# Products that nothing reads, in TensorE's waits ahead of x's turning and in the routing

### What does this kernel compute?

```python
h = rmsnorm(x, g_pre_mix[l]) * (1.0 + scale1) + shift1
z = h @ w_in[l] + b_in[l]
...                                       # attention and gMLP branches, merged
y = merged @ w_out[l] + b_out[l]
x = x + gate1 * rmsnorm(y, g_post_mix[l])

h = rmsnorm(x, g_pre_ffn[l]) * (1.0 + scale2) + shift2
logits = (xt @ w_router).astype(jnp.float32) + b_router.astype(jnp.float32)
top_vals, top_idx = lax.top_k(logits, TOP_K)          # 4 of 32 experts for each token
gates = jax.nn.softmax(top_vals, axis=-1)
...                                       # assignments grouped by expert
hb = xb @ w1[e] + b1[e]
act = g * jax.nn.sigmoid(SWIGLU_ALPHA * g) * (lin + 1.0)
return act @ w2[e] + b2[e]
```

### Which lines change?

TensorE issues additional products whose results nothing reads. Ahead of x's turning there are 20 products of the identity matrix with itself, written to bank 0, which the first projection starts anew later. In the routing there are products of the identity matrix with `slot_iota` (128 x 256), written to bank 2: three and one ahead of the two halves of the second tile's turning, two ahead of each tile's logits, three ahead of the wait for the chosen experts, and two after the gates are turned.

```diff
--- before.py
+++ after.py
@@ -1067,7 +1067,13 @@
         def _(pe):
             mm, tr = nc.tensor.matmul, nc.tensor.transpose
 
+            def keep_busy(n, bank, moving):
+
+                for _ in range(n):
+                    mm(banks[:, bank, 0:moving.shape[1]], ident[:], moving, start=True, stop=True)
+
             pe.wait_ge(consts_ready, 1)
+            keep_busy(20, 0, ident[:])
             pe.wait_ge(diag_ready, TT)
             for k in range(KT):
                 for m in range(TT):
@@ -1276,10 +1282,13 @@
             pe.wait_ge(route_in, 16 * 4)
             for m in range(TT):
                 for h in range(2):
+                    if m:
+                        keep_busy(3 if h == 0 else 1, 2, slot_iota[:])
                     pe.wait_ge(h2_ready, 2 * m + h + 1)
                     for k in range(4 * h, 4 * h + 4):
                         last = tr(h2T_ps[:, m, k, :], h2[:, m, k * P:(k + 1) * P], ident[:])
                     last.then_inc(h2T_full, 1)
+                keep_busy(2, 2, slot_iota[:])
                 for k in range(KT):
                     if k % 4 == 0:
                         i = 2 * m + k // 4
@@ -1291,6 +1300,7 @@
                               hT[:, k, m * P:(m + 1) * P], wr[:, k, :], start=(k == 0),
                               stop=(k == KT - 1))
             last.then_inc(logits_full, 1)
+            keep_busy(3, 2, slot_iota[:])
             pe.wait_ge(chosen_ready, 1)
             pe.wait_ge(consts_ready, 5)
             E = EXPERTS
```

### What did one profiled run look like?

One profiled execution on the slowest core, in us unless ns is written; L12 is line 12 of the kernel. 1 busy time (PEld: TensorE's weight loads), 2 busy tenths in 40 slices (PEclk: granted clock), 3 DMA queues, 4 the chain that ended last, 5 costly groups with the idle time before them and its releaser, 6 DMA issues.

```text
span 1136.0 us, 31138 instructions
## 1 busy us (share of the span) xinstructions
PE 947.0 (83%) x13084; PEld 583.4 (51%) x13085; DVE 221.4 (19%) x460; ACT 166.0 (15%) x433; POOL 82.2 (7%) x261
## 2 busy tenths in 40 slices
PE   5998999897978787568787899979699979689974
PEld 5866875564545444334444455545355535355542
DVE  6489333410101010001001011101011101011103
ACT  2214211220101010001111011101011101011102
POOL 0000000010101000000101011101011101011000
PEclk9999999699989898889999899989899989899988
DMA  9997957789999999999999969999999999999995
GB/s 380 425 400 295 409 243 296 274 363 430 430 434 430 432 430 430 432 430 429 432 429 432 432 278 415 432 430 431 432 430 431 432 430 431 434 432 435 426 430 234
DMA packets 23958, 456.62 MB, mean 402 GB/s; under 512 B 2936, under 2 KB 3192, under 8 KB 4352
## 3 DMA queue, kind: packets, MB, share of 16 engines
q1 hardware_dynamic: 23792, 456.28, 94.6%
q10 hardware_dynamic: 144, 0.03, 0.0%
HBM read 455.25 MB, written 1.05 MB: 402 GB/s over the span
## 4 chain that ended last, share of the span: by engine, by line
PE 51%; DMA 40%; ACT 3%; DVE 2%; issue 2%; another core or an unknown queue 1%; SPq 0%; DVEq 0%; ACTq 0%
DMA weight_slots<-w_mlp 38%; PE banks L1351 29%; PE banks L1120 4%; PE banks L1321 3%; PE banks L1329 3%; PE banks L1252 2%; PE banks L1271 2%; PE banks L1342 2%; DMA weight_slots<-w_mod_late 2%; PE banks L1106 2%; PE banks L1336 1%; ACT work_sb L696 1%; ACT weight_slots L577 1%; PE banks L1074 1%
## 5 line engine op out<-in xcount | busy, mean ns | idle before, releaser
L1351 PE MATMUL banks<-weight_slots,work_sb 128*32 128x256 f32 x9408 | 576.4, 393 | 75.0 <-DMA weight_slots<-w_mlp 47.8
L1351 PEld LDWEIGHTS banks<-weight_slots,work_sb 128*32 128x32 f32 x9408 | 310.5, 114 | 302.9 <-DMA weight_slots<-w_mlp 57.9
L1024 DVE TENSOR_SCALAR work_sb<-banks 128x256 f32<-128x256 f32 x49 | 20.8, 425 | 667.8 <-PE banks L1351 667.8
L1342 PE MATMUL banks<-b1q,bsel 128*32 128x256 f32 x784 | 69.1, 428 | 80.7 <-DMA weight_slots<-w_mlp 75.2
L506 POOL TENSOR_TENSOR gsel<-sel,gates 128x128 f32<-128x128 f32 x98 | 38.3, 412 | 730.2 <-PE banks L1385 729.9
L688 ACT ACTIVATE work_sb<-work_sb 128x256 f32<-128x256 f32 x49 | 20.4, 417 | 460.9 <-DVE work_sb L1024 460.9
L1342 PEld LDWEIGHTS banks<-b1q,bsel 128*32 128x32 f32 x784 | 24.1, 119 | 109.3 <-DMA weight_slots<-w_mlp 81.5
L1120 PE MATMUL banks<-weight_slots 128*128 128x256 f32 x288 | 66.1, 387 | 5.0 <-ACT weight_slots L568 5.0
L1120 PEld LDWEIGHTS banks<-weight_slots 128*128 128x128 f32 x288 | 55.1, 194 | 15.0 <-ACT weight_slots L568 5.8
L1329 PE MATMUL banks<-work_sb,gm 32*128 32x256 f32 x800 | 57.3, 400 | 0.6 <-ACT work_sb L699 0.6
L1321 PE MATMUL banks<-h,sel 128*32 128x256 f32 x784 | 53.2, 389 | 0.0
(11 more groups left out here) (207 smaller groups left out, 519.2 us busy)
## 6 DMA issues: line engine op xcount, KB each, us to landing
weight_slots<-w_mlp SPq DMA_DIRECT2D x64, 4096.0 KB, 36.7
weight_slots<-w_mlp SPq DMA_DIRECT2D x64, 2048.0 KB, 39.8
weight_slots<-w_mod_late SPq DMA_DIRECT2D x8, 2048.0 KB, 16.9
weight_slots<-w_mod_early SPq DMA_DIRECT2D x8, 1024.0 KB, 16.9
weight_slots<-w_in SPq DMA_DIRECT2D x2, 4096.0 KB, 26.7
weight_slots<-w_in SPq DMA_DIRECT2D x4, 1024.0 KB, 19.8
weight_slots<-w_br SPq DMA_DIRECT2D x1, 4096.0 KB, 12.3
weight_slots<-w_out SPq DMA_DIRECT2D x1, 4096.0 KB, 15.8
```

Of the source, the lines that this page charges most:

```text
L1342: mm(bank[part[q], :], bsel[:, bias_row + q // 2, :], b1q[:, (q % 2) * QW:(q % 2 + 1) * QW], start=True, stop=False)
L1351: last = mm(bank[part[q], :], turned[:, at:at + BLK], w[:, k % 4, c:c + QW], start=(begins and k == 0), stop=(k == KT - 1))
```

### What were the times without the change?

| what | value |
|---|---|
| time, median of 3 runs | 1139.11 us (1137.83 to 1140.37) |
| time of the profiled execution | 1137.75 us |
| its span | 1136.0 us |
| TensorE matmul busy | 947.0 us (83%) |
| VectorE / ScalarE / GpSimd busy | 221.4 / 166.0 / 82.2 us |
| mean granted TensorE clock | 0.941 |
| DMA moved | 456.62 MB, mean 402 GB/s |
| chain that ended last | PE 51%, DMA 40% |

### What did the forecast say?

The prediction took the stream of expert weights, started late by the routing's serial chain, to set the time: 1139.1 - 4.3 (full-clock savings) + 0.2 (filler delay) + 0.6 (partial clock fall) = 1135.6 us, range 1132.8 to 1139.7 us.

### What happened to the run time?

The edit hardly moved the run time (-0.31%).

| what | before | after |
|---|---|---|
| time, median of 7 runs each | 1139.11 us (1137.50 to 1140.38) | 1134.99 us (1132.89 to 1136.57) |
| ratio, 95% interval | | 0.9969 (0.9958 to 0.9980) |
| time of the profiled execution | 1137.75 us | 1135.06 us |
| its span | 1136.0 us | 1133.3 us |
| TensorE matmul busy | 947.0 us | 954.6 us |

What follows compares the result with a forecast made beforehand.

Steps and rivals of the forecast that it cites:

- the products that run at the full clock: Routing chain: gather, table product, second tile's turning and logits get faster if the clock holds, about 4.3 us saved.
- The clock may fall for a part: Routing: the clock may still fall for part of the stretch, since the 32-column logit products remain; 0.6 us taken off.
- Gather and table product: Routing: gather 1.93 us against 1.05 us at the full clock, saving 0.9 us; the table product behind it about 0.9 us.
- Second tile's turning 0.9 us and logits 1.5 to 1.8 us: Routing: the turning (1.97 us) saves half its time, 0.9 us; the logits (3.62 us) save 1.5 to 1.8 us.
- The added products delay little: Routing: two or three products cost 0.4 to 0.7 us at full clock but stand in waits; 0.2 us delay in all.
- The load that waits for the logits goes out some 2 us earlier: Routing: this load goes out some 2 us earlier, so the stream of expert weights can follow.
- The 20 products at the start save nothing: Ahead of x's turning: may save 1.5 to 2 us at 16 us; counted nothing, as the chain waits for a queued transfer.
- The strongest way to the other side: Routing: clock falls as before, fillers take twice as long and delay the waiting product, about 0.8 us; 1139.9 us.

### Why was the prediction right?

**The cause is the clock in the routing.** The prediction said that the products would hold TensorE's granted clock up between the two halves of the layer, so that the serial chain ahead of the expert loop gets shorter and the stream of expert weights starts earlier. That is what was measured. The granted clock was 0.50 from 210 to 226 us before and is 1.00 throughout after; from the end of the output projection to the first refill of a weight slot it took 25.4 us before and takes 22.5 us after. With the products in the routing alone the kernel took 1135.1 us (ratio 0.9976), with those at the start alone 1138.1 us (ratio 1.0002), with both 1135.0 us (ratio 0.9969, 0.9958 to 0.9980) against 1139.1 us before (1138.7 us in the runs beside the first two of these). With the later half of the routing's waits left unfilled the clock fell again to 0.50 at about 217.5 us and the gather was back at 1.94 us; filled, it took 1.07 us.

The time follows the stretch from the projection's end to the first refill. With the later half unfilled it was 2.0 us shorter than before and the kernel gained 2.4 us by the ratio; with all of the routing's products, in three sets of runs with and without those at the start, it was 2.7 to 2.8 us shorter and the gain 2.7 to 3.8 us; without the two products ahead of the second tile's logits it was 3.5 us shorter and the gain 4.7 and 5.5 us.

The Trainium skill, "TensorE: Matmul & The Clock Gate", Part 1, says that the default state is throttled and that activity releases the throttle. The trace agrees: the clock was 0.84 in 208 to 210 us before, after an idle time of 1.0 us and the thin logits products, and 1.00 with the waits filled.

**The forecast of 1135.6 us lay within 0.6 us of the measured 1135.0 us, but the sum had mis-sized terms, and that it came so close is in part luck.** It set 4.3 us for the products that run at the full clock, less 0.2 us for delays by the added products and 0.6 us for a clock that falls in part of the stretch: 3.5 us. Term by term:

- *The clock may fall for a part, 0.6 us.* It did not fall at all.
- *Gather and table product, 0.9 us each.* The gather saved 1.93 - 1.07 = 0.86 us and the table product 2.09 - 1.15 = 0.94 us. That was right; but from the gather's start to the first bias product 1.53 us were saved and not 1.8 us or more, since TensorE then stood idle for 0.80 us ahead of the bias product, where it had been 0.18 us. ScalarE's copy, for which it waits there, ended 0.58 us before the bias product began (0.04 us before the change); what filled that time the profile does not show.
- *Second tile's turning 0.9 us and logits 1.5 to 1.8 us.* Together they saved 1.3 us. Without the two products ahead of the logits they saved 2.0 us: 1.6 us in the logits, as forecast, but only 0.4 us in the turning. Halving the turning's time overlooked that its second half waits for VectorE, which was ready 0.6 us after the turning's start, and that one added product stands between the halves.
- *The added products delay little, 0.2 us in all, and two or three of them cost 0.4 to 0.7 us.* This step failed as well, and cost the sum 0.5 us as the turning did. Two such products cost 0.87 us on TensorE. The two products ahead of the second tile's logits stood in no wait: ScalarE had the turned half copied 0.9 us before the logits began. Leaving these two out took the stretch from the projection's end to the first refill from 22.5 to 21.8 us. The time went to 1133.2 us with the products at the start and to 1133.0 us without, which agrees in direction, but the noise is too large to give the 0.7 us from the times. The wait was real for the first tile (1.0 us in the trace before) and the same line serves both tiles; for the second, the turning had covered ScalarE's copy, and the trace before showed no wait there.
- *The load that waits for the logits goes out some 2 us earlier.* Counted from the projection's end it went out 1.3 us earlier (9.9 us in place of 11.2 us).

In sum the products at the full clock saved 3.6 us and not 4.3 us, the two products cost 0.7 us and not 0.2 us, and the clock cost nothing and not 0.6 us: the routing saved 2.8 us in the trace, not 3.5 us. The unneeded 0.6 us covered half of the other two errors. The ratio, 3.5 us with an interval of 2.3 to 4.8 us, holds both. In the profiled pair the projection's end was 1.4 us earlier, too, and the lead of 4.2 us at the first refill had shrunk to 2.7 us at the last. The runs do not bear out either as an effect of the change. A second trace of the changed kernel had its projection end at 206.1 us, as before the change, and in the expert loop the clock falls at different waits in different traces, each time for up to 1.7 us, and the lead fell and rose between the two ends (2.7 us at 534 us, 4.0 us at 907 us).

One thing stays open. With neither the products at the start nor the two ahead of the second tile's logits the kernel gained 5.5 us by the ratio (4.0 to 6.8 us), while its stretch to the first refill is only 3.5 us shorter than before.

**The 20 products at the start save nothing, as predicted, though not only for the reason given.** The prediction held that the transfers queued until 75 us swallow what x's turning gains. x's turning took 3.84 us instead of 5.89 us, 2.2 us sooner done. But the next product waits for VectorE's sums of the modulation weights: TensorE was idle for 2.22 us behind the turning, and that product came only 0.6 us ahead (16.34 against 16.98 us), where 1.5 to 2 us had been forecast. Behind that idle time the clock fell to 0.50 (20 to 24 us), where it had been 1.00, and the first projection's end was 2.0 us later than before (51.97 against 49.98 us). The transfer behind which the chain then waits landed at 75.2 us against 75.1 us, so neither the gain nor the loss came through. With the products at the start alone the clock also fell earlier in the routing, in one trace, and the time stayed where it was.

**The strongest way to the other side** was that the clock falls all the same and the added products run at half speed in the way. In none of the five traces with all or all but two of the routing's products did the granted clock leave 1.00 between the projection and the first expert block.

### What carries over to other kernels?

Where a serial chain of small products and short waits for other engines shows the lower granted clock, and its end releases the stream that bounds the kernel, filling the waits with products that nothing reads (fillers) gives back about half of the time of those slow products that wait for nothing else. Filling only the first part of the chain was not enough here: the clock fell again behind the first longer wait left unfilled, of 1.5 us, while unfilled waits of 0.8 to 0.9 us between filled ones did no harm. Fill only waits that will still be there at the full clock: look for the releaser's end in the trace, since a filler in a loop body may sit in a wait for one iteration and ahead of ready work in the next. Before counting a gain at the start of a kernel, see which other engine the next product waits for, and what a longer idle time then does to the clock.

### What did the runs show of the hardware?

Executions of one kernel differ in whether the clock falls at a given wait. Behind a wait of 3.0 to 3.6 us near 97 us, the 48 records that follow took 10.63 us in three traces and 12.11 to 13.65 us in five; two traces of the very same kernel had 10.63 and 12.31 us. The three with 10.63 us all had the products at the start, as had one of the five, so these products may shift the odds; the medians show nothing of it. In the expert loop the first 32 records after a DMA wait took from 1.93 to 3.64 us. The runs of one kernel spread over 2 to 5 us. The Trainium skill, "TensorE: Matmul & The Clock Gate", Part 1, calls the warm-up at a kernel's start run-variable; these traces show such a variation behind waits in a kernel's middle.

The clock also fell with TensorE hardly idle. In the kernel before it went to 0.50 at about 209.4 us. Behind the output projection TensorE had run one turning of 1.0 us, had been idle for 1.0 us and was at the first tile's thin logits products. In the changed kernel it was idle for 0.93 us at 216.5 us and for 0.80 us at 221.6 us, between filled stretches, and the clock stayed at 1.00.

One filler of 128 x 256 took 0.43 us on the chain at the full clock, so the 13 in the routing are an estimated 13 x 0.43 = 5.6 us of TensorE's time. Of these the runs show 0.7 us in the way, those of the two products ahead of the second tile's logits. The single one between the two halves of the second tile's turning may cost up to 0.3 us (VectorE had the second half ready at 210.62 us, its turning began at 210.94 us); it was not tried alone.
